# Two layers of convolution, windowed attention, gating and experts: the last rotation and the mask move ahead of eleven taps on VectorE, three projection blocks move up on TensorE

## What was changed

On TensorE three blocks of the projection change place, and on VectorE the six taps that stood between the rotations 3 and 4 now follow the last rotation and the memsets of the mask. No instruction is added or dropped.

```diff
                 turn_values(l)
                 scores(l, 0)
+                channels(5, 1)
                 conv_mean(l)
-                channels(5, 1)
+                channels(6, 0)
                 scores(l, 1)
                 turn_probs(l, 0)
                 turn_gates(l)
                 conv_var(l)
-                channels(6, 0)
+                channels(6, 1)
                 conv_spread(l)
                 scores(l, 2)
-                channels(6, 1)
...
                 taps(1, 0, 4)
                 join_taps(l, 0)
-                for n, hi in enumerate((8, 14, 20, 26)):
+                for n, hi in enumerate((8, 14, 20)):
                     rope(l, n, qr[:, n, :])
                     taps(1, hi - (4 if n == 0 else 6), hi)
+                rope(l, 3, qr[:, 3, :])
                 rope(l, 4, kr)
                 for g in range(2):
                     link(dve.memset(bank[4 + g][0:64, :].rearrange("p (h k) -> p h k", h=4)[:, :, 0:64], -1e30))
                 dve.sem_inc(mask_set, 1)
                 dve.memset(wsT[64:P, :, 0:64], 0.0).then_inc(ws_zeroed, 1)
-                taps(1, 26, TAPS)
+                taps(1, 20, TAPS)
```

## What the kernel has to compute

```python
h = x @ w_in + b_in
a, g = h[..., OFF_CONV:OFF_CONV + CONV_CH], h[..., OFF_CONV + CONV_CH:OFF_Q]
c = causal_depthwise_conv(a * jax.nn.sigmoid(g), conv_w, conv_b)      # 31 taps, 256 channels
c = jax.nn.silu(layer_norm(c, conv_ln_g, conv_ln_b))
q = partial_rotary(q, pos); k = partial_rotary(k, pos)                # 8 and 2 heads of 64
att = sliding_window_sink_attention(q, k, v, sinks)                   # window 128, blocks of 64
gm = spatial_gating(gelu(h[..., OFF_GMLP:]), ...)
m = concatenate([c, att, gm], axis=-1) @ w_out + b_out
x = layer_norm(DN_ALPHA * x + m)
x = layer_norm(DN_ALPHA * x + moe_ffn(x))
```

## The kernel as it stood

| | |
|---|---|
| time, median of 3 runs | 1076.16 us (1071.06 to 1076.63) |
| the profiled execution's own time | 1071.47 us |
| its span | 1069.7 us |
| busy: TensorE, VectorE, ScalarE, GpSimd | 985.6, 811.4, 655.5, 543.6 us |
| granted TensorE clock, mean | 0.962 |
| chain that ended last: TensorE, VectorE | 56%, 23% |
| first mixing stage in the chain | 0 to about 184 us |
| second mixing stage in the chain | from about 520 us |

### Its profile

How to read it: one execution, slowest core, us unless ns; L and a number is a source line. 1 busy time by engine, 2 the same in 40 slices (tenths; PEclk the granted TensorE clock), 3 DMA queues, 4 the chain that set the end, 5 groups by cost and what they waited for, 6 DMA issues and landing times.

```text
span 1069.7 us, 15510 instructions
## 1 busy us (share of the span) xinstructions
PE 985.6 (92%) x4852; PEld 791.8 (74%) x4852; DVE 811.4 (76%) x967; ACT 655.5 (61%) x737; POOL 543.6 (51%) x291
## 2 busy tenths in 40 slices
PE   7989998599999999999979979994999999999995
PEld 5877777488888888877668757783788888888882
DVE  5996757777778787777877977477877777777876
ACT  5324723377878887777523346423778788887861
POOL 1635354246565666655325364540656565656553
PEclk9998999599999999999999989996999999999998
DMA  8634293399999999994813211743999999999961
GB/s 290 225 91 168 72 339 125 126 323 359 356 357 367 329 336 357 331 356 148 262 40 119 79 48 40 265 162 112 320 372 359 355 359 363 357 364 335 365 229 81
DMA packets 122305, 268.51 MB, mean 251 GB/s; under 512 B 10524, under 2 KB 26044, under 8 KB 121761
## 3 DMA queue, kind: packets, MB, share of 16 engines
q1 hardware_dynamic: 111136, 247.14, 64.0%
q0 software_dynamic: 11136, 20.96, 7.4%
HBM read 259.19 MB, written 27.79 MB: 268 GB/s over the span
## 4 chain that ended last, share of the span: by engine, by line
PE 56%; DVE 23%; SPq 6%; DMA 5%; issue 4%; POOL 3%; ACT 2%; DVEq 1%; ACTq 0%; POOLq 0%
PE bank L777 26%; PE bank L795 14%; PE bank L431 8%; DVE bank L1174 7%; SPq L334 5%; DMA w_up<-in_exp_w_up 2%; POOL xtok L1623 2%; DVE xTl L1143 2%; PE bank L755 2%; PE bank L749 1%; DVE moemem L1430 1%; DVE wl L1143 1%; DVE w_gate L1150 1%; DVE small L1138 1%; DMA moemem<-x_rows,gather_idx 1%
## 5 line engine op out<-in xcount | busy, mean ns | idle before, releaser
L1672 POOL TENSOR_TENSOR wl<-w_down,wh 128x2048 fp32r<-128x2048 f32 x33 | 153.1, 4639 | 146.3 <-ACT wh L1042 146.3
L1143 DVE TENSOR_TENSOR wl<-w_gate,wh 128x2048 fp32r<-128x2048 f32 (+1 forms) x75 | 170.1, 2268 | 50.5 <-ACT wh L1042 33.3
L1143 DVE TENSOR_TENSOR wl<-w_up,wh 128x2048 fp32r<-128x2048 f32 x66 | 151.1, 2293 | 29.1 <-ACT wh L1042 28.0
L1042 ACT ACTIVATE wh<-w_up 128x2048 fp32r<-128x2048 f32 x66 | 126.5, 1917 | 30.5 <-PE bank L795 22.5
L1042 ACT ACTIVATE wh<-w_down 128x2048 fp32r<-128x2048 f32 x66 | 126.7, 1920 | 29.8 <-PE bank L777 29.1
L777 PE MATMUL bank<-wh,xTl 128*128 128x512 f32 x528 | 143.9, 395 | 1.1 <-DVE xTl L1143 1.1
L777 PE MATMUL bank<-wl,xTh 128*128 128x512 f32 x528 | 143.1, 393 | 1.7 <-DVE wl L1143 1.7
L777 PE MATMUL bank<-wh,xTh 128*128 128x512 f32 x528 | 144.0, 395 | 0.2 <-ACT wh L1042 0.2
L1609 POOL TENSOR_TENSOR wl<-w_gate,wh 128x2048 fp32r<-128x2048 f32 x16 | 73.6, 4604 | 127.9 <-ACT wh L894 127.5
L1042 ACT ACTIVATE wh<-w_gate 128x2048 fp32r<-128x2048 f32 x66 | 126.5, 1916 | 12.1 <-PE bank L795 6.9
L1143 DVE TENSOR_TENSOR xTl<-bank,xTh 128x512 fp32r<-128x512 f32 (+1 forms) x168 | 89.7, 573 | 51.4 <-issue 21.3
(11 more groups left out here) (228 smaller groups left out, 1802.1 us busy)
## 6 DMA issues: line engine op xcount, KB each, us to landing
w_up<-in_exp_w_up SPq DMA_DIRECT2D x32, 2048.0 KB, 19.5
w_down<-in_exp_w_down SPq DMA_DIRECT2D x32, 2048.0 KB, 19.0
w_gate<-in_exp_w_gate SPq DMA_DIRECT2D x32, 2048.0 KB, 18.8
w_gate<-in_w_in SPq DMA_DIRECT2D x13, 1024.0 KB, 5.7
w_gate<-in_w_out SPq DMA_DIRECT2D x8, 1024.0 KB, 5.0
y_rows<-moemem SPq DMA_DIRECT2D x8, 512.0 KB, 9.6
x_rows<-xtok POOLq DMA_DIRECT2D x8, 512.0 KB, 3.0
w_up<-y_rows SPq DMA_DIRECT2D x8, 512.0 KB, 5.0
```

The source lines that it names most:

```text
L1042: act.activation(wh[s][:, :], slot[r][p][:, cols], ACT.Copy).then_inc(half_high, 1)
L1143: return dve.tensor_tensor(out, src, high.bitcast(F32), ALU.subtract)
L1672: pool.tensor_tensor(wl[s][:, :], slot[r][p][:, cols], wh[s][:, :].bitcast(F32), ALU.subtract)\
```

## Timing with the edit

The kernel now needs 0.69% more time.

| | before | with the change |
|---|---|---|
| median, 5 runs each | 1074.83 us (1071.06 to 1076.63) | 1082.91 us (1078.94 to 1084.85) |
| ratio, 95% interval | | 1.0069 (1.0047 to 1.0091) |
| the profiled execution's own time | 1071.47 us | 1078.94 us |
| its span | 1069.7 us | 1077.1 us |

The account below looks back on a forecast made before the run. The prediction took VectorE to bound this stretch, with TensorE waiting for its mask and taps. A loss of 4.5 us a layer, 9 us for two, gave 1076 + 9 = 1085 us, range 1078 to 1091.

Parts of the forecast that it names:

- VectorE's last rotation is held by GpSimd: On VectorE: the last rotation's product, due near 70.6 us, is held to about 74.9 by GpSimd's 4.60 us subtraction.
- Six taps had filled the time of the subtraction, unhindered: On VectorE before the change: six taps with sums in PSUM ran 4.05 us in this stretch without being held.
- The mask comes no sooner, the gap of 2.79 us ahead of the first scores stays: On TensorE before the first scores: the wait for rotations and mask stays 2.79 us.
- The mean 4 us later, half to one us more from the low clock: Path through the mean: six taps come 4.0 us later; block 5,1 partly at low clock adds 0.5 to 1 us.
- The mean, the next block and the second scores in the same order as before: On TensorE after block 5,1: these three keep their order and come about 4 us later.
- The third block taken ahead only empties TensorE later: On TensorE later: the block's absence only leaves it idle, since VectorE's held operation at 111.51 ends the wait.
- 4.5 us a layer, and the later stages hang on it: Sum of the delays: 4.5 us a layer, 9 us for two, passed on to the later stages.
- The other side, 1074 us if the product isn't held: Strongest opposing case: product not held, mask 4 us sooner, TensorE without gaps at full clock, last tap no sooner: about 1074 us.

## Looking back

### Why the prediction was right, and where it was not

The forecast was 1085 us with a range of 1078 to 1091, 9 us above the 1076 that it started from; measured were 1082.91 us against 1074.83 before, 8.1 us more. The main cause is the one that was forecast: in each layer VectorE's last rotation now meets a subtraction of GpSimd and is held by it, 4.64 us for an operation of 0.69. The forecast went by the following steps.

- **VectorE's last rotation is held by GpSimd.** Right, and it is the main cause of the loss. The forecast was that one operation of this rotation, a product of two SBUF operands due near 70.6 us, is held to about 74.9; it started at 71.65 and ended at 76.3, and in the second layer it took 4.77 us. With VectorE's part of the change alone the kernel took 1083.5 us, the whole loss. With the change complete and only GpSimd's subtraction moved behind the last rotation it took 1071.3 us and the product 0.69, while that move in the kernel before gave 1073.3 against 1075.0.
- **Six taps had filled the time of the subtraction, unhindered.** Right. With their sums in PSUM they took 4.05 us under it, and 4.05 us as well when the subtraction was moved away from them. In the order of before, the rotation came when GpSimd was nearly done (0.87 us); the change exchanged what could run beside GpSimd and what could not. The last tap came 4 us later: with VectorE's part alone the mean of the convolution started 3.9 us later in each layer.
- **The mask comes no sooner, the gap of 2.79 us ahead of the first scores stays.** Right: 2.79 us, and the first scores started 9.74 us after the last rotation's matmul, before and after.
- **The mean 4 us later, half to one us more from the low clock in the block of 24 matmuls that now stands ahead of it.** In the second layer it was 3.9 us, in the first 5.35. In the first layer this block ran at the lower clock for a part and took 6.9 us by the chain of waits, where it takes 5.5 at the full clock, so 1.4 us more, above the forecast.
- **The mean, the next block and the second scores in the same order as before, "about 4 us later".** Too large. The second scores started 3.2 and 2.4 us later. In the first layer TensorE came from the block without a gap and the mean ran at the full clock, 1.88 us, where before it took 3.78 (granted clock 0.51 over 82 to 87 us).
- **"The third block taken ahead only empties TensorE later", put at nothing.** This step failed. The wait itself did cost nothing, as VectorE's held operation ends it in either order, but TensorE was idle for 7.68 us ahead of the second transposes of the attention's probabilities (1.16 before), and the granted clock was 0.62 in the six us after that, against 1.00. From the second to the third transposes it took 1.6 and 1.5 us more in the two layers, and the experts start later by it. With TensorE's part alone, where VectorE isn't held at its last rotation, the kernel still took 1079.9 us; in its first layer nearly the whole loss, 2.3 of 2.4 us, comes behind such an idle time.
- **4.5 us a layer, and the later stages hang on it.** Measured were 4.1 and 3.7 us at the start of the experts. That the sum came out so near is in part luck, as three errors cancelled. The second scores were 1.3 and 2.1 us less late than the 4.5 us of the sum. From there to the second transposes 0.7 and 0.3 us were gained that the forecast didn't have, mostly since a block of matmuls happened to keep the full clock, 1.6 us in each layer; whether that belongs to the change isn't shown, as in the run with GpSimd's subtraction moved the block of one layer lost it again. And 1.6 and 1.5 us were lost after the idle time. In sum TensorE's new order, beside a late mask, neither added to nor took from what VectorE's order cost, within the intervals of the two runs.
- **The other side, 1074 us if the product isn't held.** That case was made on the chip by the move of GpSimd's subtraction, and took 1071.3 us. The same move in the kernel before gave 1.7 us, with an interval that reaches no difference.

What would have led to the step that failed: the trace of before showed what idle time can cost. The mean took 3.78 us there, behind gaps of 2.79 and 1.42 us; the same four matmuls take 1.88 at the full clock.

### What to carry to other kernels

An engine's list is also a timetable against the other engines: before an operation of VectorE with two SBUF operands is moved, look for what GpSimd is doing at the new place, and keep the operations with a PSUM operand for the time of its long ones. If the move is wanted, move GpSimd's operation as well; here one wait turned a loss of 8.1 us into a time 3.6 us below the kernel before, though the kernel before with the same wait comes within 2.0 us of that, a difference that isn't clear of noise. When work is taken ahead on TensorE, look at the later wait that it leaves empty: here another engine ended that wait in either order, so its length cost nothing, but the matmuls behind 7.68 us of idle time lost about 1.6 us a layer to the lower clock.

### What the runs showed of the hardware that was not expected

The same idle time of 2.8 us ahead of the first scores of the attention didn't always have the same effect. The 32 matmuls behind it took 3.82 us and 2.12 us in the two layers of the changed kernel, 2.12 and 3.12 us with TensorE's part alone, 3.82 and 2.64 us before. That is up to 1.7 us for the scores and, with TensorE's part alone, 3.2 us for the start of the convolution's mean behind them (17.4 and 20.5 us after the last rotation's matmul), with the same list in both layers. The Trainium skill, "TensorE: Matmul & The Clock Gate", section "What's actually happening", says that the clock has just two levels, and the granted clock of 1.00 over 74 to 90 us of that run and 0.76 over 622 to 636 agrees with a mixture of two. Which gap is followed by the lower clock isn't settled by its length here, so a single trace can put an effect of the order of 1 to 3 us on either side.

Not every operation of VectorE that starts beside a running operation of GpSimd is held to its end. Before the change, a product of 8 columns (L1195) started at 83.89 us, 0.23 us into a multiplication of 2.8 us on GpSimd, and took 0.89 us (0.17 elsewhere); the pair of small operations behind it then ran to 86.54, about where that multiplication ended. Why the first came free sooner isn't shown.
